# A hybrid decoder layer on eight cores: the attention product with V stationary and the softmax sums taken with the exponentials

**Profiler page.** One profiled execution on the slowest core, in us unless ns is written; L12 is line 12 of the kernel. 1 busy time (PEld: TensorE's weight loads), 2 busy tenths in 40 slices (PEclk: granted clock), 3 DMA queues, 4 the chain that ended last, 5 costly groups with the idle time before them and its releaser, 6 DMA issues.

```text
span 1914.4 us, 31610 instructions; the slowest of 8 cores (1905.5 to 1914.4 us)
## 1 busy us (share of the span) xinstructions
PE 1792.0 (94%) x10160; PEld 898.3 (47%) x10160; DVE 1060.3 (55%) x1975; ACT 701.8 (37%) x1329; POOL 241.7 (13%) x459
## 2 busy tenths in 40 slices
PE   6999999799999999999999989999988998798995
PEld 2444544344555545444555544544455555443442
DVE  1235465456655575556766576555767676427425
ACT  1115232153422332253443344334455565423412
POOL 2111111011111111111111101111100000011110
PEclk9999999899999999999999999999999999899998
DMA  9999998589878899899767868789955454588792
GB/s 148 184 168 167 188 163 131 98 179 170 137 132 145 134 181 175 141 198 168 134 124 134 144 122 168 134 158 181 160 94 89 69 87 79 121 142 144 136 174 65
DMA packets 86430, 271.17 MB, mean 142 GB/s; under 512 B 9344, under 2 KB 13440, under 8 KB 86272
## 3 DMA queue, kind: packets, MB, share of 16 engines
q0 software_dynamic: 68000, 235.50, 75.5%
q1 hardware_dynamic: 18272, 33.64, 5.4%
HBM read 487.80 MB, written 16.78 MB: 264 GB/s over the span
## 4 chain that ended last, share of the span: by engine, by line
PE 81%; DVE 7%; issue 4%; ACT 4%; DMA 3%; DVEq 0%; POOL 0%; ACTq 0%; POOLq 0%
PE scr L510 35%; PE pb L510 34%; PE pb L635 3%; PE pb L653 2%; DMA ring<-wpk 2%; ACT P L798 2%; PE scr L586 2%; PE scr L620 2%; DVE bm L1013 1%; PE pb L586 1%; DVE bm L1019 1%; PE scr L559 1%; DMA xb<-xT 1%; PE scr L622 1%; ACT tb L744 1%
## 5 line engine op out<-in xcount | busy, mean ns | idle before, releaser
L510 PE MATMUL pb<-xb,ring 128*128 128x512 bf16 x2480 | 585.7, 384 | 4.2 <-DVE tb L880 3.3
L510 PE MATMUL scr<-xb,ring 128*128 128x512 bf16 x2192 | 509.0, 383 | 26.5 <-DMA xb<-xT 16.2
L1126 POOL DMA_DIRECT2D ring<-wpk x441 | 234.4, 533 | 1622.1 <-PE scr L510 590.3
L510 PEld LDWEIGHTS pb<-xb,ring 128*128 128x128 bf16 x2480 | 237.1, 99 | 268.8 <-issue 19.3
L510 PEld LDWEIGHTS scr<-xb,ring 128*128 128x128 bf16 x2192 | 211.2, 98 | 278.5 <-issue 44.6
L798 ACT ACTIVATE P<-scr,bias 128x256 bf16<-128x256 f32 (+1 forms) x416 | 155.3, 477 | 105.0 <-DVE bias L1033 87.0
L510 PE MATMUL pb<-hF,ring 128*128 128x512 bf16 x804 | 180.9, 382 | 3.5 <-DMA ring<-wpk 3.5
L510 PE MATMUL scr<-hF,ring 128*128 128x512 bf16 x796 | 181.7, 386 | 0.9 <-DVE hF L1078 0.9
L510 PEld LDWEIGHTS scr<-hF,ring 128*128 128x128 bf16 x796 | 78.3, 99 | 96.3 <-issue 9.1
L880 DVE SCALAR_TENSOR_TENSOR tb<-tb,pb 128x512 f32<-128x512 f32 x87 | 59.7, 686 | 113.5 <-ACT tb L744 113.3
L510 PEld LDWEIGHTS pb<-hF,ring 128*128 128x128 bf16 x804 | 77.9, 98 | 94.3 <-issue 6.3
(11 more groups left out here) (136 smaller groups left out, 1776.6 us busy)
## 6 DMA issues: line engine op xcount, KB each, us to landing
ring<-wpk POOLq DMA_DIRECT2D x441, 512.0 KB, 8.9
xf<-xT SPq DMA_DIRECT2D x4, 2048.0 KB, 33.9
spill<-xf SPq DMA_DIRECT2D x32, 256.0 KB, 11.1
hF<-spill SPq DMA_DIRECT2D x24, 256.0 KB, 9.6
outT<-xf SPq DMA_DIRECT2D x24, 256.0 KB, 9.5
xb<-xT POOLq DMA_DIRECT2D x3, 1024.0 KB, 14.2
KT<-spill SPq DMA_DIRECT2D x8, 256.0 KB, 7.8
outT<-KT SPq DMA_DIRECT2D x8, 256.0 KB, 2.3
```

Of the source, the lines that this page charges most:

```text
L510: ins = e.matmul(pbk[b][:, :], lhsT=w[:, c0:c0 + 128], rhs=rhs(i), start=(i == 0), stop=(i == last))
L1126: e.dma_start(out=ring[slot][:], in_=src).then_inc(*landed("slot%d" % slot, gi))
```

**Timings so far.**

| what | value |
|---|---|
| time, three runs | 1914.57, 2039.28, 2070.45 us (median 2039.28) |
| the profiled execution | 1916.03 us |
| its span, slowest core | 1914.4 us (all cores 1905.5 to 1914.4) |
| mean granted clock by core | 0.978 to 0.982 |
| PE busy | 1792.0 us, 94%, 10,160 matmuls |
| DVE, ACT, POOL busy | 1060.3 (55%), 701.8 (37%), 241.7 us (13%) |
| chain that ended last | PE 81%, DVE 7%, issue 4%, ACT 4%, DMA 3% |
| maximum over a row's first 1,024 scores (L1013, DVE) | 64 times, mean 1,219 ns |
| exponentials (L798, ACT) | 155.3 us busy in tiles 2 and 3, 477 ns mean |

**Computes.**

```python
def reference(x, ...):
    x = layer_norm(ALPHA * x + 0.5 * swiglu(x, ffn1_w_up, ffn1_w_down), ln1_g, ln1_b)
    mix = hybrid_mixer(x, w_in, ...)     # block-sparse attention and a short gated convolution
    x = layer_norm(ALPHA * x + mix, ln2_g, ln2_b)
    return layer_norm(ALPHA * x + 0.5 * swiglu(x, ffn2_w_up, ffn2_w_down), ln3_g, ln3_b)

# inside moba_attention, for each head; a query sees its own block of 256 keys
# and the three past blocks whose mean key it matches best
p = jax.nn.softmax(jnp.concatenate([s_sel, s_own], axis=-1), axis=-1)
out = einsum('hqnk,hqnkd->hqd', p_sel, v_sel) + einsum('hqnk,hqnkd->hqd', p_own, v_own)
```

**Change tried.** V becomes the stationary operand and PT the moving one, so the product comes out with channels on the partitions and needs no turning back. In tiles 0 and 1 one product serves four rows of a head (up to 512 columns a matmul), in tiles 2 and 3 two rows (up to 256). The denominators are summed by the exponentials' `accum_out`; VectorE multiplies P by the reciprocal before it is transposed. The column of ones goes. PT becomes one buffer, double only in tile 0. Down units of 22 blocks become two of 11 that share a bank. The fill of a row is cut in thirds; tile 0's down units are mixed with its convolutions. The feed-forward gate uses two buffers for three, the squares two buffers of their own, and the second tile's x is loaded some panels earlier.

```diff
+def together(t):
+    return (4, 4, 2, 2)[t]
+def turned_at(t, h, s):
+    if t == 0:
+        return 2048 * (h % 2), 512, 128 * s
+    w = 128 * together(t)
+    return 0, w, 128 * (s % together(t))
...
     if t == 0:
-        return mixed(convs, ups(1, 1, 8)) + downs(1, 1)
+        return mixed(convs[:8], ups(1, 1, 8)) + mixed(convs[8:], downs(1, 1))
...
     def product(p):
-        return [("PV",) + p, ("DV",) + p]
-
-    def back(p):
-        return [("OT",) + p] + ([("AO", t, p[1], p[2] // 2)] if p[2] % 2 == 1 else [])
+        g = together(t)
+        return [("PV",) + p, ("AO", t, p[1], p[2] // g)] if p[2] % g == g - 1 else []
+    def scaled(p):
+        return [("SC",) + p]
...
-        deep = any(u[0] == "D" for u in mine)
-        k = max(1, (len(mine) + 1) // 3)
-        A, B, C = ([], mine[:1], mine[1:]) if deep else (mine[:k], mine[k:2 * k], mine[2 * k:])
+        n = len(mine)
+        cuts = (n + 2) // 3, (2 * n + 2) // 3
+        if t in (0, 3) and any(u[0] == "D" for u in mine):
+            cuts = 0, 1 if t == 0 else 2
+        A, B, C = mine[:cuts[0]], mine[cuts[0]:cuts[1]], mine[cuts[1]:]
         out += [("S",) + row + (0,), ("S",) + row + (1,), ("RM",) + row + (0,), ("RM",) + row + (1,)]
         out += A + (product(pp) if pp else []) + [("EX",) + row + (0,), ("EX",) + row + (1,)]
         out += turned(p, 0) if p else []
-        out += B + (back(pp) if pp else [])
+        out += (scaled(row) if t == 0 else []) + B
         out += turned(p, 1) if p else []
-        out += C
+        out += (scaled(row) if t > 0 else []) + C
...
                 n = row_chunks(t, s)
                 for c in range(n):
-                    ins = e.matmul(prod, lhsT=PT[r % 2][:, c, :], rhs=VV[:, c, h, 0:129], start=(c == 0), stop=(c == n - 1),
-                                   skip_group_check=True)
+                    q = 128 * max(0, c - row_chunks(t, s - g + 1) + 1)
+                    o, w, _ = turned_at(t, h, s)
+                    ins = e.matmul(pbk[5][:, q:w], lhsT=VV[:, c, h, :], rhs=PT[:, o + c * w + q:o + (c + 1) * w],
+                                   start=(c == 0), stop=(c == n - 1), skip_group_check=True)
-            def turn_back(t, h, s):
-                e.wait_ge(*at("dv", t, h, s))
-                e.transpose(pback[:, (s % 2) * 128:(s % 2) * 128 + 128], ob[s % 2][:], identb[:]).then_inc(*sig("mm", "OT", t, h, s))
...
                         e.activation(out=P[r % 2][:, k0:k0 + n], in_=scores_at(t, h, s, k0, n), func=AF.Exp, bias=b,
-                                     scale=1.0).then_inc(*sig("expp", t, h, s, i))
+                                     scale=1.0, accum_out=den[r % 2][:, i:i + 1]).then_inc(*sig("expp", t, h, s, i))
...
-            def divide(t, h, s):
-                e.wait_ge(*at("mm", "PV", t, h, s))
-                e.reciprocal(out=rden[s % 2][:], in_=prod[:, 128:129]).then_inc(*sig("rec", t, h, s))
+            def row_scale(t, h, s):
+                i = s % 2
+                n = len(row_exps(t, s))
+                e.wait_ge(*at("expp", t, h, s, n - 1))
+                total = den[i][:, 0:1]
+                if n > 1:
+                    e.tensor_reduce(out=den[i][:, 7:8], in_=den[i][:, 0:n], axis=AX.X, op=ALU.add).then_inc(*sig("rec", t, h, s, "sum"))
+                    e.wait_ge(*at("rec", t, h, s, "sum"))
+                    total = den[i][:, 7:8]
+                e.reciprocal(out=rden[i][:], in_=total).then_inc(*sig("rec", t, h, s))
                 e.wait_ge(*at("rec", t, h, s))
-                e.tensor_scalar(out=ob[s % 2][:], in0=prod[:, 0:128], scalar1=rden[s % 2][:, 0:1], scalar2=None,
-                                op0=ALU.mult).then_inc(*sig("dv", t, h, s))
+                w = 128 * row_chunks(t, s)
+                e.tensor_scalar(out=P[i][:, 0:w], in0=P[i][:, 0:w], scalar1=rden[i][:, 0:1], scalar2=None,
+                                op0=ALU.mult).then_inc(*sig("psc", t, h, s))
```

More of the change, by code:

```diff
@@ L57, in blocks_of @@
     if kind == "D":
-        _, t, w, n = unit
-        return "D%d" % w, range(n * 22, n * 22 + 22)
+        _, t, w, n, part = unit
+        return "D%d" % w, range(n * 22 + 11 * part, n * 22 + 11 * part + 11)
     if kind in ("K", "Q", "W"):
@@ L196, in stage_ffn @@
     out = [("U", t, w, j, u) for j in range(NJ) for u in range(2)]
-    return out + [("D", t, w, n) for n in range(8)]
+    return out + [("D", t, w, n, part) for n in range(8) for part in range(2)]
 def with_norm(units, t, li, at, step, rows=True):
@@ L237, in downs @@
     def downs(tt, w, n0=0, n1=8):
-        return [("D", tt, w, n) for n in range(n0, n1)]
+        return [("D", tt, w, n, part) for n in range(n0, n1) for part in range(2)]
     if t == 0:
-        return mixed(convs, ups(1, 1, 8)) + downs(1, 1)
+        return mixed(convs[:8], ups(1, 1, 8)) + mixed(convs[8:], downs(1, 1))
     if t == 3:
@@ L252, in stage_rows @@
     fill = fill_of(t)
-    weight = [22 if u[0] == "D" else 0 if u[0][0] == "L" else 8 for u in fill]
+    weight = [11 if u[0] == "D" else 0 if u[0][0] == "L" else 8 for u in fill]
     total = sum(weight)
@@ L281, in stage_rows @@
         out += turned(p, 0) if p else []
-        out += B + (back(pp) if pp else [])
+        out += (scaled(row) if t == 0 else []) + B
         out += turned(p, 1) if p else []
-        out += C
+        out += (scaled(row) if t > 0 else []) + C
         pp, p = p, row
-    last = [product(pp) + turned(p, 0), back(pp) + turned(p, 1), product(p), back(p)]
+    last = [product(pp) + turned(p, 0), turned(p, 1), product(p), []]
     return out + fill, last
@@ L313, in plan @@
         out += [("W", t, n) for n in range(8)]
-    out += with_norm([("D", 2, 2, n) for n in range(8 - HELD, 8)], 3, 1, 1, 0)
+    out += with_norm([("D", 2, 2, n, part) for n in range(8 - HELD, 8) for part in range(2)], 3, 1, 2, 0)
     out += with_norm([x for x in stage_ffn(3, 2)], 2, 2, 4, 2)
@@ L361 @@
 SIGNALS = ["mm", "silu", "gh", "hid", "resid", "sq", "acc", "lnd", "rstd", "xhat", "xbn", "xfn", "kt", "ks", "km", "qv",
-           "vva", "vvd", "gsel", "bmax", "negm", "bias", "expp", "ta", "td", "rec", "dv", "ao", "cvh", "halo_in", "ub",
+           "vva", "vvd", "gsel", "bmax", "negm", "bias", "expp", "psc", "ta", "td", "rec", "ao", "cvh", "halo_in", "ub",
            "halo_out", "tapa", "tap", "co", "sga", "gy", "mrg", "setup", "cons", "xfl", "vecl", "identl", "tril", "pastl"] + \
@@ L386, in build_program @@
         KT = sb("KT", [128, NH * S], BF16)
-        VV = sb("VV", [128, S // 128, NH, 130], BF16)
+        VV = sb("VV", [128, S // 128, NH, 128], BF16)
         xf = sb("xf", [128, 8 * T], F32)
@@ L394, in build_program @@
         P = [sb("P%d" % i, [128, S], BF16) for i in range(2)]
-        PT = [sb("PT%d" % i, [128, 16, 128], BF16) for i in range(2)]
-        ob = [sb("ob%d" % i, [128, 128], BF16) for i in range(2)]
+        PT = sb("PT", [128, 4096], BF16)
         acc1 = sb("acc1", [128, T], F32)
@@ L420, in build_program @@
         rden = [sb("rden%d" % i, [128, 1], F32) for i in range(2)]
+        den = [sb("den%d" % i, [128, 8], F32) for i in range(2)]
         scr = es.enter_context(nc.psum_tensor("scr", [128, 4 * T], F32))
@@ L427, in build_program, with pt @@
         pturn = pbk[4][:, :].bitcast(BF16)
-        pback = pbk[5][:, 384:512].bitcast(BF16)
-        prod = pbk[5][:, 0:129]
+        def pt(t, h, s, c, n=1):
+            o, w, q = turned_at(t, h, s)
+            return PT[:, o + c * w:o + (c + n) * w].rearrange("p (c q) -> p c q", q=w)[:, :, q:q + 128]
         def scores_at(t, h, s, k0, n):
@@ L459, in sq @@
         def sq(n):
-            return sh if n % 2 == 0 else sa
+            return tb[2 + n % 2]
         def stat_after(src):
@@ L500, in weight, with group @@
                 return gi, ring[gi % NSLOT], (blk % 16) * 128
-            def group(unit, b, rhs, first=None):
+            def group(unit, b, rhs, first=None, opens=True, closes=True):
                 _, blocks = blocks_of(unit)
@@ L509, in group @@
                         first(i)
-                    ins = e.matmul(pbk[b][:, :], lhsT=w[:, c0:c0 + 128], rhs=rhs(i), start=(i == 0), stop=(i == last))
+                    ins = e.matmul(pbk[b][:, :], lhsT=w[:, c0:c0 + 128], rhs=rhs(i), start=(opens and i == 0), stop=(closes and i == last),
+                                   skip_group_check=not (opens and closes))
                     if i == last:
@@ L539, in up, with down @@
                 group(unit, b, lambda k: xb[t % 2][:, k, :], first)
[L541 to L544, removed]
+            def down(t, w, n, part):
+                unit = ("D", t, w, n, part)
+                if part == 0:
+                    b, before = any_bank(unit, ("resid", "D", t, w, n))
+                    open_bank(before)
+                else:
+                    b = bank_of[unit] = bank_of["D", t, w, n, 0]
                 def first(k):
-                    if n == 0 and k >= NJ - 3:
-                        e.wait_ge(*at("hid", t, w, k))
```

(73 more changed lines are left out.)

**Forecast.** TensorE, busy 94% of the span, was taken to bound the kernel. Terms 4 + 7 + 26 + 10 + 5 - 15 = 37 us less, from 1914.6 to about 1878 us, between 1850 and 1920; slower by over 2% 0.09.

**Outcome.** Change in run time: -0.68%.

| | before | after |
|---|---|---|
| time, median of five runs | 1918.24 us | 1903.14 us |
| ratio of the undisturbed runs, 95% interval | 1 | 0.9932, 0.9913 to 0.9952 |
| profiled execution, and the span of its slowest core | 1916.03, 1914.4 us | 1902.91, 1901.4 us |
| PE busy, matmul records | 1792.0 us, 10,160 | 1769.0 us, 9,283 |
| DVE, ACT busy | 1060.3, 701.8 us | 1092.3, 742.7 us |

The kernel is faster by 0.7%, about 13 us, where 37 were forecast. The trace of the kernel after has 9,456 weight loads and 9,283 matmuls: 173 records of matmuls are missing, so its PE busy time is a little low. First the page of the kernel after: the chain that ended last, by engine and by line.

What follows compares the result with a forecast made beforehand.

Steps and rivals of the forecast that it cites:

- 52 us of gains: Whole kernel: time saved by wider matmuls, no transposes back, fewer waits and the new fill, 4 + 7 + 26 + 10 + 5 us.
- Fewer, wider matmuls: Attention product on TensorE: same columns in 512 matmuls for 1,088, about 62 us becomes 58, 4 us less.
- The turning back and the product's waits: TensorE: 128 transposes back go (7 us) with 26 us of waiting; about half the product's 21 us wait for ScalarE's copies stays.
- the product side: Attention product on TensorE: 4 us from wider matmuls, 7 from transposes removed, 26 and 10 from waits, 47 us together.
- The fill: Late in the first tile's rows: finer down units and even fill cut TensorE's idle 11 us and lift clock 0.89; 5 us.
- I give back 15 us in the last tile, nothing elsewhere: Last tile: VectorE's scale, up to 1.2 us a full row, 1.5 with sum and reciprocal, and ScalarE's sums cost 15 us.
- The strongest way to the other side: Last tile: exponentials 0.2 us longer each, cycle 2.5 us longer in 32 rows, 80 us against 52 gained: about 1943 us.

**Why the prediction missed: the costs of the last tile were taken at about a third of their size.**

The prediction was 1878 us, from 52 us of gains less 15 us given back. The kernel took 1903 us. With the sums and the scale left out in tiles 2 and 3 (the scale with its sum over the pieces and its reciprocal) it took 1855.4 us, a span of 1852.8 us on cores 0 to 3 against 1911.7 before and 1897.1 after. So the gains, with these two costs out of the way, are 59 us (56 against the executions of the kernel before that ran beside it), and the two costs are 44 us. The gains came out within 7 us of the forecast, the costs at three times it. That is the main cause of the measured outcome: the softmax sums and the scale of the exponentials take 44 of 59 us back, 39 of them in the last tile.

**Fewer, wider matmuls: small, as forecast.** The forecast was 4 us, as the product's columns stay. A pair of rows of the last tile takes 16 matmuls of up to 256 columns in 1.86 us where two rows took some 2.1 us before; no run takes this term apart. The Trainium skill's page "TensorE: Matmul & The Clock Gate", in the section "Wait — 56ns, not 53.3ns?", puts the spacing of matmuls at full clock at the columns over 2.4 GHz and about 2.5 ns more; this case's trace agrees, with 57 ns for 129 columns and 215 ns for 512, and by it 576 fewer matmuls give an estimated 1.4 us.

**The turning back and the product's waits: gone, but worth less than forecast.** The 26 us of waiting for the divided rows are gone, and the product's own waits fell from 21.3 to 2.0 us, where half was expected to stay. Yet the product side, forecast at 47 us with its 4 and 7 us of matmuls, gave only 23: the span was 1876.1 us with the new fill alone and 1852.8 us with the new product on top and the two costs out of the way. The new fill alone had already brought the two waits from 26.3 to 15.5 and from 21.3 to 10.3 us.

**The fill: far more than forecast.** The prediction gave it 5 us beyond the waits it shares with the product. With the new fill alone on the old product the span fell by 35.6 us: 15.5 in the first tile, 15.2 in the last, 7 between, less 2 at the start (30 in all against the executions of before that ran beside it). With the old fill put back into the new kernel it rose by 30.6 us. So the fill is worth some 30 us in either order, and that the sum of all gains came out near the forecast is in part luck: this term was some 25 us too low and the product side some 20 too high. What the forecast had not seen is that the new fill helps the rows of the last tile as much as those of the first. In the first tile the mechanism is the forecast's: the fill alone gives 15.5 us, the product side alone 16.2, both 28.4; late in the tile TensorE's idle time fell from 11.3 us of 48 to 0.8, and the clock went from 0.89 to 1.00.

**"I give back 15 us in the last tile, nothing elsewhere": the step that failed.** The mechanism stood in the prediction: VectorE works in order, and the scale stands between a row's exponentials and the next row's maxima. Its length was bounded well: the scale took 753 ns for 2,048 columns, where the prediction allowed up to 1.2 us for a full row, and with the sum and the reciprocal some 1.3 us. From the rows of 1,024 and 2,048 columns it is 0.26 ns a column. The Trainium skill's page "VectorE: DVE Perf Modes", section "Side-by-side: where the cycles go for N=2048 bf16", has 693 ns for the fastest mode at this size, and the trace agrees within a tenth. What was missed is how much of it lands on the end: 15 us over 32 rows are 0.5 us a row, for the scale and the sums together, as if VectorE's spare time, 31% in that tile, would hide the rest. But the row is a ring: exponentials, sum and scale, next maxima, bias, next exponentials. In the timeline after the change VectorE idles for 3.9 us before the sum, and ScalarE for 3.6 us before the next exponentials. Most of what is added to such a ring is paid, however idle the engines are: leaving the scale out with its sum and reciprocal (some 1.25 us a row, 40 us) saved 26.0 us of the last tile, and leaving the sums out (0.09 us for each of 240 exponentials, 22 us) saved 18.3, both together 38.8. Even against the old product with its division, under the same new fill, the last tile is 34 us longer (535.4 against 501.3). TensorE pays more than the waits themselves: between the whole change and the kernel without the two, its waits in the last tile differ by 27 us (61.7 against 34.5, on core 2, the slowest) and its busy time by 16 us (457.0 against 441.4; 9 to 15 on the other three cores) for the same matmuls. The granted clock of that tile was 0.93 against 0.96; behind a row of such gaps one train of seven matmuls took 3.15 us at a granted clock of 0.50, where seven take 1.67.

**The strongest way to the other side was this one, over-priced.** It asked for 0.2 us more for each exponential and 2.5 us a row, 80 us. The records do show 214 ns of accumulator reading with each exponential, but most of it overlaps the next one: the spacing grew by 0.09 us. The row grew by 1.2 us on average (39 us over 32 rows), half of what this way asked, and the forecast took 0.5.

**What stays open.** With the scale behind the next row's maxima the kernel was slower, 1956.5 us, as the transposes then waited 65.6 us for it in the last tile; whether another place on VectorE is free wasn't tried, nor whether the scale would be cheaper on the result of the product. The fill's gain in the last tile wasn't taken apart into halves of down units, cuts and buffers.

**What to carry to other kernels.**

Cut the span at points that every version passes, and look at each stretch by itself: here a 0.7% gain was a gain of 28 us in the first tile and a loss of 19 in the last. When a new step stands between an engine's result and the work that opens the next round, price it near its full length on every round, not by how idle its engine is: here some two thirds of the scale's length and five sixths of the sums' were paid. And where a change brings a new schedule and new arithmetic together, time each alone: the schedule alone gave a span of 1876.1 us, the two together 1897.1. A sum that comes out right doesn't show that its terms are: here two of them missed by some 20 us each, in opposite directions.

**What the runs showed of the hardware that was not expected.**

An exponential with `accum_out` leaves a second record on ScalarE, ACTIVATION_READ_ACCUMULATOR, of 196 ns on average in tiles 0 and 1 and 214 ns in tiles 2 and 3. It starts before the exponential's record ends, and the next exponential starts before it ends: at 256 columns the spacing is 0.45 us with it and 0.36 us without, so its real cost in a series is 0.09 us, less than half of its record.
